# Halo chunks in three even pieces, logits per token tile, slab 4 earlier and a tenth cast slab in a trunk with a mixture of experts

## The chip, the cores and the metric

The kernel runs on all 8 cores of one Trainium2 chip. Every core takes 1,024 of the 8,192 tokens and streams all weights itself; the cores exchange nothing. The metric is the device time of the slowest core, in microseconds (us). Two runs of the kernel before gave 2722.58 and 2722.83 us, median 2722.7.

## The reference, cut to what matters

```python
def reference(x, ...):
    h = rmsnorm(x, norm_mix_g)                        # 8192 x 2048
    proj = h @ w_in                                   # 2048 -> 4096: u (1024), b, c, v (1024 each)
    y_a = multiscale_pool(u, w_pool, pool_scale)      # trailing means over 2, 4, 8, 16 tokens
    y_b = b * causal_conv3(c * v, conv_w)
    x = x + concat(y_a, y_b) @ w_out                  # 2048 -> 2048
    h2 = rmsnorm(x, norm_ffn_g)
    x = x + hierarchical_moe(h2, ...)                 # best of 4 groups, best 2 of its 8 experts
    return rmsnorm(x, norm_final_g)
# expert e on its tokens: (silu(xb @ w_gate[e]) * (xb @ w_up[e])) @ w_down[e]
# logits: h2 @ [w_router_group | w_router_expert], 36 columns; all weights arrive in float32
```

The weights of the 32 experts are 32 x 3 x 2048 x 1024 float32 numbers, 805 MB, and every core reads all of them.

## The kernel before, in words

Engines are programmed one by one and meet at semaphores. Nearly all of SBUF is one tensor, the arena, in which buffers are carved by hand; the PSUM banks are `pb0` to `pb7`. All weight transfers are issued by GpSimd (POOL), in an order written out in `pool_program`: they are cast from float32 to bf16 on the way. POOL stops at each wait, so what stands behind a wait is not issued before it.

**Input projection.** 32 chunks of 128 columns of `w_in`, four window buffers. A chunk multiplies 16 weight blocks of 128x128 by the 1,040 columns of `hT`: 1,024 tokens and 16 tokens of halo, which the pools and the convolution of chunks u, c and v need; b chunks need no halo. The columns are cut into A (512), B (512) and H (16), each in a PSUM bank. `pe_pieces` runs over A alone and then over B and H together (L666 to 670). ScalarE copies the pieces to float32 buffers `fb` (L804), VectorE pools, convolves and gates. Window n+4 is loaded when chunk n is done (L404).

**Output projection.** 32 jobs: four slices of 512 columns by eight token tiles, 16 matmuls of 512 columns a job (L690), on weights `w_out` that arrive in four transfers into two buffers. VectorE adds the result to x (L1179), TensorE transposes the new 128x512 block in float32 (L520), ScalarE copies it to `xT` (L856). After the second job of a slice TensorE multiplies the router weights with the whole `xT` of the slice before (`pe_logits`, L531: 36 output rows, 512 columns, both token halves). The last slice's logits come after all jobs; they are copied, transposed (L705), scaled and biased. Then come the routing on VectorE (`dve_route`, L1033 to 1074), ranks by matmuls (L712 to 716), the selection matrix S (L1115). In the last slice VectorE also makes the normalized tiles `h2` (L1029); all eight of them come before the routing.

**Experts.** Each weight matrix of an expert is two slabs, [128, 8192]: six slabs an expert (2 gate, 2 up, 2 down, in the order gate, up, gate, up, down, down), 192 in all. Slab n goes to ring buffer n mod 6 and is issued when slab n-6 has been read. TensorE gathers the expert's tokens (L591), multiplies by gate and up (L615), by down (L634), and spreads the result over all tokens (L560), which VectorE adds to x (L1107). Six ring buffers share memory with what came before: slab 0 with norm buffers, 1 with the windows, 2 with `fb`, 3 with the first half of `hT`, 4 with the second half of `hT` and then `xT`, 5 with the odd `w_out` buffer and then the router's scratch. So slab 4 waits for the last logits (`lgp`, L436) and slab 5 for the routing weights (`Wb`, L438).

**Cast slabs.** Some slabs are cast beforehand: `convert_early` (L373 to 379) copies a slab from float32 to bf16 inside HBM in four pieces of 32 rows (512 KB written, 1 MB read each). The slab's later load then reads 2 MB and not 4 MB. Before, nine slabs are treated so, numbers 6, 12, ..., 54, in 36 pieces. The first such load waits for all pieces (`d_early`, L367). Pieces go out between other transfers: 22 in the loop over the windows, 5 behind it, 6 behind the last `w_out` transfer, and 3 behind a wait for `d_g2`, the load of the norm's weights by SP (L329), which itself starts when 24 output jobs are done.

## Time and profile before

| | before |
|---|---|
| median of the runs | 2722.7 us |
| the profiled execution | 2725.98 us, span 2724.9 us (core 6, the slowest; the others 2712.2 to 2722.8) |
| busy share of the span | PE 75%, VectorE 38%, ScalarE 12%, GpSimd 5% |
| DMA queue of POOL | 36496 packets, 447.33 MB, 96.9% of 16 engines |
| HBM | 886.88 MB read, 27.26 MB written: 335 GB/s over the span |
| input projection, output projection | about 50 to 283 us, 283 to 420 us |
| first gate matmul of expert 0, of expert 31 | 443.1 us, 2622.9 us |

The profile shows one execution on its slowest core. Times inside it are microseconds from the start of the span. PE is TensorE, PEld its weight loads, DVE VectorE, ACT ScalarE, POOL GpSimd. MB are counted as written, so a cast slab's load and a plain one both count 2 MB; a plain one reads 4 MB.

### The profile page before, as it was taken

The numbers are of one execution on the slowest core, as the hardware profiler recorded it, in microseconds if no ns is written. First come the engines' busy times: TensorE is split into PE (matmuls) and PEld (weight loads), VectorE is DVE, ScalarE is ACT, GpSimd is POOL, SyncE is SP. The second block draws the span as 40 slices with busy tenths as digits, with TensorE's granted clock in tenths as the row PEclk, the third lists the DMA queues.
The fourth block names the chain that finished last, engine by engine and source line by source line (L and its number), as shares of the span: only waits on it lengthen the run. The fifth ranks groups of instructions, "written<-read, shape, count | busy, mean of one in ns | idle before, by whom it ended". The sixth has DMA issues, their size and how long they took to land.

```text
span 2724.9 us, 30747 instructions; the slowest of 8 cores (2712.2 to 2724.9 us)
## 1 busy us (share of the span) xinstructions
PE 2032.7 (75%) x11272; PEld 966.5 (35%) x11272; DVE 1032.7 (38%) x1485; ACT 313.5 (12%) x601; POOL 142.8 (5%) x273
## 2 busy tenths in 40 slices
PE   7999997877776777777676777667676776767764
PEld 3444444433333333333333333333333333323331
DVE  5442224444343343333333333333333333333336
ACT  4111222000000000000000000000000000000003
POOL 1111000000000000000000000000000000000000
PEclk9999998888888888877878887888878878878786
DMA  9999997999999999999999999999999999999996
GB/s 210 136 151 141 154 141 129 186 188 186 188 186 187 187 187 172 173 172 173 171 172 171 173 173 173 173 172 173 173 174 173 172 171 174 172 173 173 172 172 186
DMA packets 40560, 468.80 MB, mean 172 GB/s; under 512 B 5777, under 2 KB 8081, under 8 KB 12689
## 3 DMA queue, kind: packets, MB, share of 16 engines
q0 software_dynamic: 36496, 447.33, 96.9%
q1 hardware_dynamic: 3922, 19.52, 2.1%
q8 instruction: 96, 1.57, 0.2%
q14 instruction: 46, 0.38, 0.0%
HBM read 886.88 MB, written 27.26 MB: 335 GB/s over the span
## 4 chain that ended last, share of the span: by engine, by line
PE 63%; DVE 19%; issue 8%; another core or an unknown queue 7%; ACT 2%; DVEq 1%; DMA 0%; ACTq 0%; SPq 0%
PE pb L615 23%; DVE arena L1107 15%; PE pb L634 10%; PE pb L591 10%; PE pb L493 8%; PE pb L560 4%; PE pb L690 4%; DVE arena L1115 1%; ACT arena L811 1%; PE pb L749 1%; DVE arena L1200 1%; PE pb L571 1%; DVEq L1105 1%; PE pb L520 1%
## 5 line engine op out<-in xcount | busy, mean ns | idle before, releaser
L1107 DVE TENSOR_TENSOR arena<-pb,arena 128x512 f32<-128x512 f32 x992 | 648.1, 688 | 691.8 <-PE pb L560 650.3
L615 PE MATMUL pb<-arena 128*128 128x512 bf16 x2048 | 641.3, 483 | 95.1 <-DMA arena<-w_gate 77.5
L560 PE MATMUL pb<-arena 128*128 128x512 bf16 x992 | 415.2, 434 | 276.4 <-DVE arena L1107 274.7
L615 PEld LDWEIGHTS pb<-arena 128*128 128x128 bf16 x2048 | 242.8, 120 | 467.3 <-issue 352.1
L634 PE MATMUL pb<-arena 128*128 128x512 bf16 x1024 | 278.0, 433 | 126.5 <-DMA arena<-w_down 126.5
L1126 DVE TENSOR_SCALAR arena<-pb,arena 128x512 bf16<-128x512 f32 x124 | 93.1, 751 | 562.5 <-PE pb L634 562.5
L560 PEld LDWEIGHTS pb<-arena 128*128 128x128 bf16 x992 | 97.3, 98 | 577.5 <-issue 555.5
L591 PE MATMUL pb<-arena 128*128 128x128 bf16 x4096 | 283.7, 236 | 2.1 <-DVE arena L1115 2.1
L591 PEld LDWEIGHTS pb<-arena 128*128 128x128 bf16 x4096 | 275.3, 108 | 17.0 <-issue 2.2
L493 PE MATMUL pb<-arena 128*128 128x512 bf16 (+1 forms) x1408 | 235.2, 324 | 3.3 <-DVE arena L953 3.3
L634 PEld LDWEIGHTS pb<-arena 128*128 128x128 bf16 x1024 | 108.6, 109 | 271.5 <-issue 192.1
L493 PEld LDWEIGHTS pb<-arena 128*128 128x128 bf16 x1408 | 109.9, 97 | 127.1 <-issue 8.7
L876 ACT ACTIVATE arena<-pb 128x512 f32<-128x512 f32 x64 | 34.7, 595 | 1006.0 <-PE pb L615 1006.0
L822 ACT CAST arena<-pb 128x512 bf16<-128x512 f32 x128 | 74.9, 585 | 574.6 <-PE pb L591 574.6
L690 PE MATMUL pb<-arena 128*128 128x512 bf16 x512 | 117.2, 383 | 2.6 <-DVE arena L1017 2.6
L1200 DVE TENSOR_TENSOR arena<-pb,arena 128x512 bf16<-128x512 f32 x64 | 41.2, 686 | 154.8 <-PE pb L615 154.8
L571 PE MATMUL pb<-arena 128*128 128x128 bf16 x256 | 20.2, 224 | 90.4 <-DVE arena L1115 90.4
L811 ACT COPY arena<-pb 128x1024 bf16<-128x1024 bf16 x32 | 32.4, 1012 | 428.6 <-PE pb L571 428.6
L370 POOL DMA_DIRECT2D arena<-w_up x64 | 33.8, 528 | 708.8 <-PE pb L615 684.6
L690 PEld LDWEIGHTS pb<-arena 128*128 128x128 bf16 x512 | 50.4, 99 | 57.8 <-issue 5.3
L370 POOL DMA_DIRECT2D arena<-w_down x63 | 33.3, 529 | 707.1 <-PE pb L634 642.5
L370 POOL DMA_DIRECT2D arena<-w_gate x55 | 29.1, 528 | 623.2 <-PE pb L615 584.6
(110 smaller groups left out, 696.1 us busy)
## 6 DMA issues: line engine op xcount, KB each, us to landing
arena<-w_up POOLq DMA_DIRECT2D x64, 2048.0 KB, 66.2
arena<-w_down POOLq DMA_DIRECT2D x63, 2048.0 KB, 66.4
arena<-w_gate POOLq DMA_DIRECT2D x55, 2048.0 KB, 66.5
early<-w_gate POOLq DMA_DIRECT2D x36, 512.0 KB, 18.3
arena<-early POOLq DMA_DIRECT2D x9, 2048.0 KB, 58.2
arena<-w_in POOLq DMA_DIRECT2D x32, 512.0 KB, 13.3
arena<-xh SPq DMA_DIRECT2D x8, 1024.0 KB, 17.1
arena<-w_out POOLq DMA_DIRECT2D x4, 2048.0 KB, 21.3
```

Of the source, the lines that this page charges most:

```text
L370: h.dma_start(out=t.ring[b], in_=slab_source(t, n)).then_inc(s.d_ring[b], 16)
L493: ins = h.matmul(t.bk[bank_of((pc, n))][:, 0:hi - lo], lhsT=w[:, kk, :], rhs=t.hT[:, kk, lo:hi], start=(kk == 0), stop=(kk == KD - 1))
L560: h.matmul(t.bk[4 + job % 2], lhsT=t.ST[eb][:, i * P:(i + 1) * P], rhs=t.Yb[:, nb * 512:(nb + 1) * 512], start=True, stop=True).then_inc(s ...
L591: ins = h.matmul(t.bk[b][:, dk * P:(dk + 1) * P], lhsT=t.h2[:, i, c * P:(c + 1) * P], rhs=Se[:, i, :], start=(i == 0), stop=(i == NT - 1))
L615: ins = h.matmul(t.bk[b0 + nh], lhsT=t.XeT[:, kk, :], rhs=w[:, k8, nh * 512:(nh + 1) * 512], start=(kk == 0), stop=(kk == KD - 1))
L634: ins = h.matmul(t.bk[4 + job % 2], lhsT=t.hidT[:, c, :], rhs=w[:, c, nn * 512:(nn + 1) * 512], start=(c == 0), stop=(c == KH - 1))
L690: ins = h.matmul(t.bk[job % 3], lhsT=t.mixT[:, i, kk, :], rhs=t.wout[n % 2][:, kk, :], start=(kk == 0), stop=(kk == KD - 1))
L811: h.copy(out=t.ST[e % 2], in_=t.bkb[6]).then_inc(s.st, 1)
L822: h.copy(out=t.XeT[:, 4 * q:4 * q + 4, :], in_=t.bk[b].rearrange("p (k s) -> p k s", k=4)).then_inc(s.xe, 1)
L1107: h.tensor_tensor(out=x, in0=t.bk[4 + job % 2], in1=x, op=ALU.add).then_inc(s.xc, 1)
L1126: h.tensor_scalar(out=t.Yb[:, nb * 512:(nb + 1) * 512], in0=t.bk[4 + job % 2], scalar1=t.wslot[:, e:e + 1], scalar2=None, op0=ALU.mult).th ...
L1200: h.tensor_tensor(out=t.hid[:, nh * 512:(nh + 1) * 512], in0=t.bk[2 + nh], in1=t.sg[nh], op=ALU.mult).then_inc(s.hid, 1)
```

## The change

1. **Pieces.** For halo chunks from the fourth on, the 1,040 columns are cut into X (347), Y (347) and Z (346), run over together; chunks 0 to 2 and b chunks stay as they are. The three take turns in the six banks.
2. **Logits per token tile.** `pe_logits` is now called for each of the 32 jobs, two jobs behind: the transposed block is the stationary operand, the 36 router columns stream, and the result has tokens on partitions, so that the transposes at L705 and their copies are gone. `xT` holds one block (2 KB a partition) outside slab 4's buffer.
3. **Router.** The scratch moves from slab 5's buffer to the space of the even `w_out` buffer. VectorE makes the last two `h2` tiles after the selection matrix and not before the routing; the first two gathers run over six tiles and then over the last two (`pe_first_gather`).
4. **Slabs.** Slab 4 is issued right behind the last `w_out` transfer; slab 5 waits for the 32nd job, its squares and the last logits, not for `Wb`. Ten slabs are cast beforehand, numbers 12, 18, ..., 66, in 40 pieces.

The diff, cut:

```diff
-NPRE = 9
-PRE_SLAB = {6 * (k + 1): k for k in range(NPRE)}
+NPRE = 10
+PRE_SLAB = {6 * (k + 2): k for k in range(NPRE)}
...
-PIECES = {"A": (HALO, HALO + 512), "B": (HALO + 512, TX), "H": (0, HALO)}
+PIECES = {"A": (HALO, HALO + 512), "B": (HALO + 512, TX), "H": (0, HALO),
+          "X": (0, 347), "Y": (347, 694), "Z": (694, TX)}
...
+def late_pieces(n):
+
+    if n < EARLY:
+        return ("B", "H")
+    return ("A", "B") if CHUNKS[n][0] == "b" else ("X", "Y", "Z")
...
     load_wout(h, t, s, 3)
-    convert_early(h, t, s, EARLY_AT[32] + 5, EARLY_AT[32] + 11)
+    load_slab(h, t, s, 4)
+    convert_early(h, t, s, EARLY_AT[32] + 5, EARLY_AT[32] + 9)
     h.wait_ge(s.d_g2, 16)
-    convert_early(h, t, s, EARLY_AT[32] + 11, PRE_PIECES)
-
-    h.wait_ge(s.lgp, 4)
-    load_slab(h, t, s, 4)
-    h.wait_ge(s.Wb, 1)
+    convert_early(h, t, s, EARLY_AT[32] + 9, EARLY_AT[32] + 16)
+
+    h.wait_ge(s.op, 32)
+    h.wait_ge(s.sq2, 32)
+    h.wait_ge(s.lgp, 32)
     load_slab(h, t, s, 5)
+    convert_early(h, t, s, EARLY_AT[32] + 16, PRE_PIECES)
...
-def pe_logits(h, t, s, n):
-
-    h.wait_ge(s.xT, NT * (n + 1))
+def pe_logits(h, t, s, job):
+
+    n, i = job // NT, job % NT
+    h.wait_ge(s.xT, job + 1)
     ins = None
     for c in range(4):
-        for half in range(2):
-            ins = h.matmul(t.bk[5][64 * half:64 * half + 36, :], lhsT=t.wr[:, 4 * n + c, :], rhs=t.xT[:, half, c, :],
-                           start=(n == 0 and c == 0), stop=(n == 3 and c == 3))
+        ins = h.matmul(t.bk[5][:, i * 36:(i + 1) * 36], lhsT=t.xT[:, c, :], rhs=t.wr[:, 4 * n + c, :],
+                       start=(job == 0 and c == 0), stop=(job == 31 and c == 3))
     ins.then_inc(s.lgp, 1)
...
+def pe_first_gather(h, t, s, q, tiles):
+    b = 4 + ROT_OF[("g", 0, q)] % 2
+    ins = None
+    for dk in range(4):
+        c = 4 * q + dk
+        for i in tiles:
+            ins = h.matmul(t.bk[b][:, dk * P:(dk + 1) * P], lhsT=t.h2[:, i, c * P:(c + 1) * P], rhs=t.S[:, i, :],
+                           start=(i == 0 and dk == 0), stop=(i == NT - 1 and dk == 3))
+    return ins
...
-        if i == 1 and n >= 1:
-            pe_logits(h, t, s, n - 1)
+        if job >= 2:
+            pe_logits(h, t, s, job - 2)
         if job >= 1:
             pe_slice_transposes(h, t, s, job - 1)
+    pe_logits(h, t, s, 30)
     pe_slice_transposes(h, t, s, 31)
-    pe_logits(h, t, s, 3)
+    pe_logits(h, t, s, 31)
...
-    h.wait_ge(s.h2, NT)
-    h.wait_ge(s.S, 1)
-    pe_gather(h, t, s, 0, 0)
-    pe_gather(h, t, s, 0, 1)
+    h.wait_ge(s.S, 1)
+    h.wait_ge(s.lgTd, 1)
+    h.wait_ge(s.h2, NT - 2)
+    for q in range(2):
+        pe_first_gather(h, t, s, q, range(NT - 2))
+    h.wait_ge(s.h2, NT)
+    for q in range(2):
+        pe_first_gather(h, t, s, q, range(NT - 2, NT)).then_inc(s.gp, 1)
...
-        if i == 0 and n >= 1:
-            h.wait_ge(s.lgp, n)
-        h.copy(out=t.xT[:, i // 4, :, (i % 4) * P:(i % 4 + 1) * P],
-               in_=t.bk[3 + job % 2].rearrange("p (c t) -> p c t", c=4)).then_inc(s.xT, 1)
+        if job >= 1:
+            h.wait_ge(s.lgp, job)
+        h.copy(out=t.xT, in_=t.bk[3 + job % 2].rearrange("p (c t) -> p c t", c=4)).then_inc(s.xT, 1)
...
-    dve_h2(h, t, s, NT - 2)
-    dve_h2(h, t, s, NT - 1)
+    dve_recip2(h, t, s, NT - 2)
+    dve_recip2(h, t, s, NT - 1)
     dve_route(h, t, s)
     h.wait_ge(s.rank, 1)
     dve_select(h, t, s, 0)
+    dve_h2(h, t, s, NT - 2)
+    dve_h2(h, t, s, NT - 1)
     dve_weights(h, t, s)
```

POOL's queue from the end of the projection to the first slab of expert 1, before (`early<-` are pieces, 16x16384 being 32 rows of a slab; `[waits ...]` names semaphores):

```order
L355 DMA arena<-w_out 128x8192 [waits op]
L378 DMA early<-w_gate 16x16384 x6
L378 DMA early<-w_gate 16x16384 [waits d_g2]
L378 DMA early<-w_gate 16x16384 x2
L370 DMA arena<-w_down 128x8192 [waits lgp]
L370 DMA arena<-w_down 128x8192 [waits Wb]
L368 DMA arena<-early 128x8192 [waits gu,d_early]
```

and now:

```order
L365 DMA arena<-w_out 128x8192 [waits op]
L380 DMA arena<-w_down 128x8192
L388 DMA early<-w_gate 16x16384 x4
L388 DMA early<-w_gate 16x16384 [waits d_g2]
L388 DMA early<-w_gate 16x16384 x6
L380 DMA arena<-w_down 128x8192 [waits op,sq2,lgp]
L388 DMA early<-w_gate 16x16384 x2
L380 DMA arena<-w_gate 128x8192 [waits gu]
```

Slab 4 has moved ahead of the pieces, slab 5 waits for other semaphores, there are thirteen pieces where there were nine, and slab 6 is a plain load.

TensorE from the end of the output projection to expert 0's first matmuls, before:

```order
L690 MATMUL pb<-arena 128x512 x16
L520 MATMUL pb<-arena 128x128 x8
L531 MATMUL pb<-arena 36x512 x8
L705 MATMUL pb<-arena 128x36 x8
L712 MATMUL pb<-arena 128x256
...
L591 MATMUL pb<-arena 128x128 x64
L615 MATMUL pb<-arena 128x512 x32
```

and now:

```order
L715 MATMUL pb<-arena 128x512 x16
L543 MATMUL pb<-arena 128x36 x4
L532 MATMUL pb<-arena 128x128 x4
L543 MATMUL pb<-arena 128x36 x4
L532 MATMUL pb<-arena 128x128 x4
L543 MATMUL pb<-arena 128x36 x4
L728 MATMUL pb<-arena 128x256
...
L614 MATMUL pb<-arena 128x128 x64
L638 MATMUL pb<-arena 128x512 x32
```

The logits stand between the transposes, four short matmuls at a time, and the router's transposes are gone.

## Rows read from the trace of the kernel before

**Rows 1.** The page: a costly group: busy, mean ns, idle before, releaser.
```profile
L634 PE MATMUL pb<-arena 128*128 128x512 bf16 x1024 | 278.0, 433 | 126.5 <-DMA arena<-w_down 126.5
```

**Rows 2.** Chain of waits: start, us; first gate matmuls of experts 5, 9, 11, 31.
```profile
742.00 3.61 PE pb L615 x16
...
1009.67 3.61 PE pb L615 x16
...
1155.01 3.61 PE pb L615 x16
...
2622.88 3.61 PE pb L615 x16
```

**Rows 3.** Stretches: us, busy by engine, granted clock, DMA share, GB/s.
```profile
410.00:415.00 5.00, 5.00 (x27) 2.53 (x25) 4.29 (x5) 1.30 (x4) 0.00 (x0) 1.00 0.02 3
```

**Rows 4.** Timeline of POOL, 280 to 520 us: start, us, instruction, idle before.
```profile
316.13 0.55 POOL L370 DMA_DIRECT2D arena<-w_up  x1
350.44 0.53 POOL L355 DMA_DIRECT2D arena<-w_out  x1 [33.76 <-PE pb L690]
350.95 2.91 POOL L378 DMA_DIRECT2D early<-w_gate  x6
398.78 1.45 POOL L378 DMA_DIRECT2D early<-w_gate  x3 [44.91 <-DMA arena<-g]
426.24 0.56 POOL L370 DMA_DIRECT2D arena<-w_down  x1 [26.01 <-PE pb L531]
440.53 0.53 POOL L370 DMA_DIRECT2D arena<-w_down  x1 [13.73 <-issue]
447.36 0.53 POOL L368 DMA_DIRECT2D arena<-early  x1 [6.30 <-PE pb L615]
```

**Rows 5.** L370 around 316 us: slab 3, issue to landing.
```profile
DMA to landing us min/median/max: 36.3/36.3/36.3
```

**Rows 6.** L378, 350 to 360 us: six pieces, issue to landing.
```profile
DMA to landing us min/median/max: 21.6/31.6/43.0
```

**Rows 7.** L378, 398 to 400 us: three pieces, issue to landing.
```profile
DMA to landing us min/median/max: 5.3/9.5/13.5
```

**Rows 8.** L370, 420 to 445 us: slabs 4 and 5, issue to landing.
```profile
DMA to landing us min/median/max: 16.5/16.8/17.1
```

**Rows 9.** L368, 440 to 450 us: slab 6, cast beforehand, issue to landing.
```profile
DMA to landing us min/median/max: 17.3/17.3/17.3
```

**Rows 10.** Timeline of POOL, 0 to 283 us: windows 24 to 26, at three chunks' ends.
```profile
200.42 0.55 POOL L351 DMA_DIRECT2D arena<-w_in  x1 [6.25 <-PE pb L493]
...
207.73 0.55 POOL L351 DMA_DIRECT2D arena<-w_in  x1 [6.26 <-PE pb L493]
...
214.62 0.55 POOL L351 DMA_DIRECT2D arena<-w_in  x1 [5.85 <-PE pb L493]
```

**Rows 11.** L351: all 32 windows, issue to landing.
```profile
DMA to landing us min/median/max: 5.6/13.3/19.4
```

**Rows 12.** Timeline of all engines, 395 to 490 us: start, us, instruction, idle before.
```profile
412.05 3.62 PE L690 MATMUL pb<-arena 128*128 128x512 bf16 x16
...
415.94 3.62 PE L690 MATMUL pb<-arena 128*128 128x512 bf16 x16
...
422.06 3.63 PE L531 MATMUL pb<-arena 128*36 128x512 f32 x16 [0.82 <-ACT arena L856]
...
425.86 2.35 DVE L1029 SCALAR_TENSOR_TENSOR arena<-arena 128x2048 bf16<-128x2048 f32 x1 [0.17 <-DVE arena L1024]
...
427.11 0.45 PE L705 MATMUL pb<-arena 36*128 36x36 f32 x8 [1.42 <-ACT arena L861]
...
428.13 0.51 DVE L1040 TENSOR_TENSOR arena<-pb,arena 128x144 f32<-128x144 f32 x2
...
437.30 4.99 PE L591 MATMUL pb<-arena 128*128 128x128 bf16 x64 [2.08 <-DVE arena L1115]
...
443.12 7.07 PE L615 MATMUL pb<-arena 128*128 128x512 bf16 x32 [0.82 <-ACT arena L822]
```

More of the change, by code:

```diff
@@ L81, in last_piece @@
 def last_piece(n):
-    return PJ_COUNT[("H", n)] if ("H", n) in PJ_COUNT else PJ_COUNT[("B", n)]
+    return PJ_COUNT[(late_pieces(n)[-1], n)]
 def bank_of(w):
@@ L692, in pe_program @@
         ins.then_inc(s.op, 1)
-        if i == 1 and n >= 1:
-            pe_logits(h, t, s, n - 1)
+        if job >= 2:
+            pe_logits(h, t, s, job - 2)
         if job >= 1:
             pe_slice_transposes(h, t, s, job - 1)
+    pe_logits(h, t, s, 30)
     pe_slice_transposes(h, t, s, 31)
-    pe_logits(h, t, s, 3)
-    h.wait_ge(s.lgTa, 2)
-    for half in range(2):
-        ins = None
-        for i in range(4):
-            ins = h.transpose(t.bk[6 + half][:, i * 36:(i + 1) * 36],
-                              t.lgT[64 * half:64 * half + 36, i * P:(i + 1) * P],
-                              t.ident_f[64 * half:64 * half + 36, 64 * half:64 * half + 36])
-        ins.then_inc(s.lgt, 1)
+    pe_logits(h, t, s, 31)
     h.wait_ge(s.Abf, 1)
-    h.matmul(t.bk[5][:, 0:NT * NE], lhsT=t.tri_b, rhs=t.Abf.rearrange("p i e -> p (i e)"), start=True, stop=False)
+    h.matmul(t.bk[6][:, 0:NT * NE], lhsT=t.tri_b, rhs=t.Abf.rearrange("p i e -> p (i e)"), start=True, stop=False)
     ins = None
@@ L794, in act_piece @@
     h.wait_ge(s.pj, PJ_COUNT[(pc, n)])
-    if pc == "A" and n >= 4:
+    if pc in ("A", "X") and n >= 4:
         kind, j = CHUNKS[n - 4]
@@ L833, in act_program @@
     for n in range(32):
[L834 to L838 removed]
+        for pc in late_pieces(n):
+            act_piece(h, t, s, n, pc)
     h.wait_ge(s.pj, PJ_ALL)
@@ L853, in act_program @@
         h.wait_ge(s.tf, job + 1)
[L854 to L857 removed]
+        if job >= 1:
+            h.wait_ge(s.lgp, job)
+        h.copy(out=t.xT, in_=t.bk[3 + job % 2].rearrange("p (c t) -> p c t", c=4)).then_inc(s.xT, 1)
     act_root(h, t, s, NT - 1)
[L859 to L862 removed]
+    h.wait_ge(s.rt, 3)
     h.activation(out=t.gexp, in_=t.gsh, func=AF.Exp).then_inc(s.gexp, 1)
[L864 removed]
+    h.wait_ge(s.rt, 11)
     h.activation(out=t.ed, in_=t.dlt, func=AF.Exp).then_inc(s.ed, 1)
+    h.wait_ge(s.gexp, 1)
+    h.wait_ge(s.ed, 1)
     for q in range(4):
@@ L1036, in dve_route @@
     wide = lambda ap_, n: ap_.unsqueeze(2).to_broadcast([P, NT, n])
-    half = lambda ap_, k: ap_[:, 4 * k:4 * k + 4, :]
-    for k in range(2):
-        h.wait_ge(s.lgt, k + 1)
-        h.tensor_tensor(out=half(t.lg, k), in0=t.bk[6 + k][:, 0:144].rearrange("p (i n) -> p i n", i=4),
-                        in1=t.rstd[:, 10 + 4 * k:14 + 4 * k].unsqueeze(2).to_broadcast([P, 4, 36]),
-                        op=ALU.mult).then_inc(s.rt, 1)
-    h.wait_ge(s.rt, 2)
+    h.wait_ge(s.lgp, 32)
+    h.wait_ge(s.rstd2, NT)
+    h.tensor_tensor(out=t.lg, in0=t.bk[5][:, 0:NT * 36].rearrange("p (i n) -> p i n", i=NT),
+                    in1=wide(t.rstd[:, 10:10 + NT], 36), op=ALU.mult).then_inc(s.rt, 1)
+    h.wait_ge(s.rt, 1)
     h.tensor_tensor(out=t.lg, in0=t.lg, in1=t.br.unsqueeze(1).to_broadcast([P, NT, 36]), op=ALU.add).then_inc(s.lgTd, 1)
```

87 lines of the change are left out of this document (42 added, 45 removed).

## The prediction

> **What bounds the kernel now.** I read the page first. TensorE is busy for 75% of the span, no other engine for more than 38%, but POOL's DMA queue fills 96.9% of its 16 engines. In the experts TensorE waits for weights: all 126.5 us of idle time before the down matmuls end with a `w_down` transfer [rows 1]. The chain of waits gives the pace: from expert 11 to expert 31 the first gate matmul starts every (2622.88 - 1155.01)/20 = 73.4 us [rows 2], six plain slabs of **12.23 us** each. From expert 5 to expert 9, where one slab in six was cast beforehand, it is (1009.67 - 742.00)/4 = 66.9 us, so such a slab saves **6.5 us** and costs 5.8. The queue is never dry there, so **the end is set by the queue: its work, plus the time that it stands empty.** TensorE's speed counts only where it keeps the queue empty. The stretches show where that is: from 410 to 415 us the DMA share is 0.02 while TensorE is fully busy [rows 3].
>
> POOL's timeline with the landings [rows 4 to 9] gives the queue's own clock. Slab 3 lands at 316.13 + 36.3 = 352.4. The six pieces land from 350.95 + 21.6 = 372.6 to 353.4 + 43.0 = 396.4, 4.8 us apart. POOL is released by the load of `g` at 398.3; three pieces land from 404.1 to 413.2, 4.6 apart. Then nothing: slab 4 is issued at 426.24 and lands at 442.7, slab 5 at 440.53 and 457.6, slab 6 at 447.36 and 464.7. A piece costs **4.65 us**, the mean of the two pitches weighted to the undisturbed one. From 352.4 to 464.7 are 112.3 us. The work in them is `w_out` 12.2, nine pieces 41.9, `g` 2 (396.4 to 398.3), slabs 4 and 5 24.5, slab 6 5.8, together 86.4. So **25.9 us are lost** to an empty or restarting queue.
>
> **The queue after the change.** The same stretch holds `w_out` 12.2, slab 4 12.2, thirteen pieces 60.5, `g` 2, slab 5 12.2 and slab 6 12.2 (now plain), 111.3. I add 2 for two restarts, behind a late `w_out` and behind the wait for `g` (after that wait the first of three pieces took 5.3 from issue, where 4.6 is the pitch). Slab 6 lands at 352.4 + 113.3 = 465.7, **1.0 later** than before. Behind it stand ten cast slabs where there were eight: 2 x 6.5 = **13.0 less**. The sum is -12.0. The same by causes: 23.9 of lost time filled, against 18.6 for four pieces and 6.5 given back by the tenth cast slab.
>
> Before 352.4 I take the queue as it was: it has the same items, it works without a break, and windows are only asked for earlier. Behind slab 6 the order is the same and the queue stays fed. The tail behind the last slab has the same work.
>
> **Does the cover hold?** The filling works if four issues come before the queue runs dry. They hang on TensorE.
>
> *Projection.* A chunk with halo takes 207.73 - 200.42 = 7.31, one without 6.89 for 32 matmuls of 512 columns [rows 10], 0.215 each. Three even pieces stream 1,040 columns 16 times, 6.93 at 2.4 GHz, plus some 2 ns for each matmul: 7.05. That is 0.26 on 21 chunks, 5.5. At worst it gives nothing, if short matmuls expose their weight loads. But windows land up to 19.4 after issue [rows 11], set by a full queue that gets no faster; with 4.8 less elapsed and three chunks (21.2) of lead, up to 3 are lost in one wait. I take 3.5, so the output projection starts at about 279.5 and not 283.0. ScalarE has three copies behind a chunk of 7 us, and banks return after two chunks and not three: covered. As the queue covers the projection, these 3.5 us are worth nothing by themselves.
>
> *Output projection.* A job takes 415.94 - 412.05 = 3.89 [rows 12], 3.45 for its matmuls and 0.44 for four float32 transposes, 0.11 each. Logits cost 3.5 a slice before: 16 matmuls of 512 columns in 3.63 [rows 12]. Now a job has four float32 matmuls of 36 columns on a stationary operand of 128 float32 columns. The old ones took about 4 cycles a column at 2.4 GHz, both halves side by side, in two passes; so the streaming floor is 4 x 36 x 4 cycles, **0.24 us** a job. Each of the eight passes needs its weights loaded: the eight router transposes (L705), with 36 columns and the same 128-column load, start 0.22/7 = 32 ns apart, in two row halves that overlap, so 63 ns at most for each load: 8 x 0.063 = **0.50**. If a load costs as much as a transpose, 8 x 0.11 = **0.88**. I take 0.50, as L705 has the same load and nearly the same stream. The last job's matmuls then end at T = 279.5 + 124.5 + 15 = 419.0, against 415.94 + 3.62 = 419.6 before: no change.
>
> *Tail.* The last logits are done at T + 4.1 (two transposes, two copies of 0.6, two logits). VectorE has one `h2` tile of 2.35 less two others in front, so the routing starts at T + 4.6 and not, as before, 8.6 behind (428.13). It takes the same 9.2 to the first gather (437.30); then come two `h2` tiles, 5.0, the last 16 gathers and a copy, 2.4. The first gate matmul is at T + 21.2 = 440.2, against 443.1. It reads slab 0 and lets slab 6 go at 444.4.
>
> *The four issues.* Job 16 ends at 279.5 + 16 x 4.39 = 349.7, 2.7 before the queue is dry at 352.4. SP starts `g` behind job 24; before that was at 283.0 + 24 x 3.89 + 2 x 3.5 = 383.4 and `g` was there at 398.3, now it starts at 384.9 and is there near 399, when slab 4 and four pieces have just drained (396.5). Slab 5 is issued at 423 while pieces last to 432. Slab 6 goes out at 444.4 while the last two pieces last to 454. So the new order leaves only the restarts.
>
> On this price the Trainium skill speaks against the change. TensorE: Matmul & The Clock Gate says under LDWEIGHTS (loading the stationary operand) that a load takes its columns divided by 1.2 ns, and under Weight-path perf modes that the fast load is off for float32. By that page eight loads of 128 columns would take an estimated 0.86 us a job, and the sum would be about -6. The trace's L705 transposes, 63 ns or less for such a load, speak against it; no row shows full 128-row loads with so short a stream.
>
> **Rivals.**
>
> *A. Exposed float32 loads, 0.88 a job.* T = 430. Slab 3 is followed by `w_out` only from 356 (3.5 lost more), `g` arrives near 404 (5 lost in all), slab 5 goes out at 435, still in time. Slab 6 lands at about 472: gain 13 - 7 = 6, **2717**. For it: each transpose takes 0.11, twice its stream of 53 ns. Against: a float32 transpose may stream at half rate, which explains the 0.11 without any load.
>
> *B. The same mechanism further on, slower than before.* Load (0.14, what its record lasts) and stream serialized: 8 x 0.17 = 1.37 a job. T = 445, 41 us of logits. Slab 5 goes out at 451, the queue has run dry at 434, and `g` has come 14 late. Slab 6 lands near 486 and the result is +8, **2731**. It decides from about 1.1 us a job. Against: the first 64 gathers (L591, 128 columns) start 0.078 apart with a weight load each, so loads and streams overlap [rows 12].
>
> *C. No change: the queue isn't the bound that I take it for.* The ring is full when the experts start, so the first ones are bound by TensorE and VectorE; should part of the 13 come back as waits of another kind, or neighbours' HBM traffic take what one core's fuller queue wins, the time is **2722**. Against: all late waits for weights, and steady 12.23 us a slab.
>
> *D. More than the sum.* Pieces cheaper than 4.65: where they alternate with windows, a pair takes 7.3 us at most, 3.7 each. Thirteen times 0.5 and no restart make **2704**.
>
> **How the numbers follow.** The profiled execution took 2725.98, 3.3 above the median; the sum gives 2714.0 for it and **2710.7** for the median of 2722.7: I predict **2711**. My forecast (2706 to 2716, logits between 0.24 and 0.6 a job, pieces 4.3 to 5.0) has 0.70, A 0.10, B 0.04, C 0.08, D 0.08. The range 2701 to 2721 holds the forecast, A and most of D, with 2 to 3 for the scatter that the profile shows against the runs; B and C lie outside. A change of over 2% is 54 us, about what a measurement of this kernel can tell from no change here; no case reaches it. Faster by over 2%: 0.01. Within 2%: 0.98. Slower by over 2%: 0.01.
>
> **What would show it.** DMA share near 1 from 350 to 450 us, where 410 to 425 was empty. Slab 4 issued directly behind `w_out`, near 350, slab 5 near 423, slab 6 near 444 and landing near 466. Halo chunks of 7.05. Four logits matmuls between two jobs, with jobs 4.4 apart (4.8 is A). First gate matmul at about 440 and the last expert's about 12 earlier than 2622.9. The forecast is wrong if the queue stands empty after 352 for more than some 4 us, if a piece takes over 5 us, or if the pace of a plain slab leaves 12.2.

## Result: 0.26% slower

| | before | after |
|---|---|---|
| median of the runs, taken on one chip | 2723.53 us (13 runs) | 2734.24 us (14 runs) |
| after over before | | **1.0026, 95% interval 1.0014 to 1.0039** |
| profiled execution | 2725.98 us | 2732.66 us, span 2731.6 us |

The change costs about 7 us, where a gain of 12 was predicted. The ratios here and below leave disturbed executions out, the medians don't. Chips differ by 1% (the kernel before took 2723 us on one and 2751 us on two others), so kernels of different chips are compared by their ratio to the kernel before on the same chip.

The chain of waits of the kernel after (start, us, of expert 31's first gate matmul, 2622.88 before in [rows 2]):

```profile
2629.44 3.40 PE pb L638 x15
```

The page of the kernel after, its busy line and the group of the down matmuls, to be read against [rows 1]:

```profile
PE 2012.2 (74%) x11299; PEld 1017.5 (37%) x11456; DVE 1033.0 (38%) x1484; ACT 310.2 (11%) x599; POOL 144.6 (5%) x277
...
L657 PE MATMUL pb<-arena 128*128 128x512 bf16 x961 | 268.3, 434 | 133.9 <-DMA arena<-w_down 127.0
```

The experts still wait for weights, as before: the end is set by the queue. POOL's timeline of the kernel after, 280 to 520 us (start, us, instruction, idle before), answers to [rows 4]:

```profile
319.03 0.55 POOL L380 DMA_DIRECT2D arena<-w_up  x1
356.39 0.53 POOL L365 DMA_DIRECT2D arena<-w_out  x1 [36.82 <-PE pb L715]
356.91 0.55 POOL L380 DMA_DIRECT2D arena<-w_down  x1
357.43 1.98 POOL L388 DMA_DIRECT2D early<-w_gate  x4
408.51 3.45 POOL L388 DMA_DIRECT2D early<-w_gate  x7 [49.10 <-DMA arena<-g]
438.63 0.56 POOL L380 DMA_DIRECT2D arena<-w_down  x1 [26.66 <-PE pb L543]
439.19 0.98 POOL L388 DMA_DIRECT2D early<-w_gate  x2
458.98 0.56 POOL L380 DMA_DIRECT2D arena<-w_gate  x1 [18.82 <-PE pb L638]
```

The landings, from L365's answer at 356 us (`w_out`), L388's at 357 to 360 (four pieces), L388's at 408 to 412 (seven), and L380's at 458 to 460 (slab 6), answering to [rows 6, 7, 9]:

```profile
DMA to landing us min/median/max: 16.1/16.1/16.1
```
```profile
DMA to landing us min/median/max: 33.8/40.7/47.6
```
```profile
DMA to landing us min/median/max: 8.5/22.3/33.6
```
```profile
DMA to landing us min/median/max: 21.1/21.1/21.1
```

With slab 3 (35.4 from issue), slab 4 (29.9), slab 5 (19.6) and the last pieces (23.5 and 28.5) this gives the queue's clock, step by step against the prediction:

| step | lands at | took | predicted | more |
|---|---|---|---|---|
| slab 3 | 354.4 | | 352.4 | |
| `w_out` | 372.5 | 18.1 | 12.2 + 1 | 4.9 |
| slab 4 | 386.8 | 14.3 | 12.2 | 2.1 |
| four pieces | 406.4 | 19.6 | 18.6 | 1.0 |
| `g`, seven pieces | 445.1 | 38.7 | 32.6 + 2 + 1 | 3.1 |
| slab 5 | 458.2 | 13.1 | 12.2 | 0.9 |
| two pieces | 468.2 | 10.0 | 9.3 | 0.7 |
| slab 6 | 480.1 | 11.9 | 12.2 | -0.3 |
| slab 3 to slab 6 | | 125.7 | 113.3 | 12.4 |

Slab 6 lands 14.4 later than the predicted 465.7. Behind it the span lasts 2731.6 - 480.1 = 2251.5, against 2724.9 - 464.7 = 2260.2 before: 8.7 less where 13.0 were predicted, 4.3 more. The two make the whole miss: 2732.7 measured and 2714.0 predicted for the profiled execution. On these two cores the 4.3 are 3.4 between slabs 6 and 72 (9.6 less where 13.0 were predicted) and 1.8 behind slab 190, less 0.9 in between.

The stretches of the kernel after (us, busy by engine, granted clock, DMA share, GB/s) show the main hole, which lies behind slab 3 and no longer at 410 to 415 [rows 3]:

```profile
350.00:355.00 5.00, 4.95 (x30) 3.03 (x29) 0.69 (x1) 1.21 (x3) 0.00 (x0) 1.00 0.48 95
355.00:358.00 3.00, 3.00 (x21) 2.15 (x20) 0.69 (x1) 0.72 (x2) 1.61 (x4) 1.00 0.05 8
358.00:410.00 52.00, 51.68 (x303) 32.19 (x308) 9.00 (x15) 13.26 (x35) 2.90 (x7) 1.00 0.93 142
410.00:415.00 5.00, 5.00 (x31) 3.05 (x30) 3.44 (x5) 1.57 (x5) 1.89 (x4) 1.00 0.92 105
```

TensorE is fully busy there and late: job 16, which releases `w_out`, ends near 356.4 and not at the predicted 349.7. The timeline of all engines of the kernel after, 290 to 300 us, shows why:

```profile
290.67 3.62 PE L715 MATMUL pb<-arena 128*128 128x512 bf16 x16
...
293.91 1.08 PEld L543 LDWEIGHTS pb<-arena 128*128 128x128 f32 x8
294.12 0.98 PE L543 MATMUL pb<-arena 128*128 128x36 f32 x8
...
294.82 0.51 PEld L532 LDWEIGHTS pb<-arena 128*128 128x128 f32 x4
...
295.41 3.62 PE L715 MATMUL pb<-arena 128*128 128x512 bf16 x15
```

A job lasts 295.41 - 290.67 = 4.74 us where it took 3.89 [rows 12]: the logits cost **0.85**, in eight passes of 36 columns whose loads of 128 float32 columns fill 1.08 us of the load side.

### The profile page after: what moved, and what is told of

It is laid out like the page before. It is cut to its first block, busy times and chain, and to the rows that moved or that the text cites. A ratio compares the mean times of both kernels' runs of the same rounds, so it can differ in the third digit from the quotient of the medians.

```text
span 2731.6 us, 30997 instructions; the slowest of 8 cores (2723.9 to 2731.6 us)
## 1 busy us (share of the span) xinstructions
PE 2012.2 (74%) x11299; PEld 1017.5 (37%) x11456; DVE 1033.0 (38%) x1484; ACT 310.2 (11%) x599; POOL 144.6 (5%) x277
## 4 chain that ended last, share of the span: by engine, by line
PE 62%; DVE 18%; issue 9%; another core or an unknown queue 7%; ACT 2%; DMA 1%; DVEq 1%; ACTq 0%; SPq 0%; POOLq 0%
PE pb L638 22%; DVE arena L1124 15%; PE pb L657 10%; PE pb L603 10%; PE pb L505 8%; PE pb L572 4%; PE pb L715 4%; DVE arena L1132 1%; ACT arena L833 1%; PE pb L769 1%; PE pb L543 1%; DVE arena L1220 1%; DMA arena<-w_in 1%; PE pb L583 1%
## 5 line engine op out<-in xcount | busy, mean ns | idle before, releaser
L1124 DVE TENSOR_TENSOR arena<-pb,arena 128x512 f32<-128x512 f32 x992 | 648.6, 687 | 679.9 <-PE pb L572 638.2
L638 PE MATMUL pb<-arena 128*128 128x512 bf16 x2015 | 629.0, 481 | 96.1 <-DMA arena<-w_gate 74.6
L572 PE MATMUL pb<-arena 128*128 128x512 bf16 x961 | 404.4, 437 | 289.3 <-DVE arena L1124 287.1
L638 PEld LDWEIGHTS pb<-arena 128*128 128x128 bf16 x2048 | 242.0, 120 | 456.7 <-issue 337.9
L657 PE MATMUL pb<-arena 128*128 128x512 bf16 x961 | 268.3, 434 | 133.9 <-DMA arena<-w_down 127.0
L572 PEld LDWEIGHTS pb<-arena 128*128 128x128 bf16 x992 | 97.4, 98 | 579.5 <-issue 557.5
L603 PE MATMUL pb<-arena 128*128 128x128 bf16 x4032 | 277.4, 236 | 0.0
L603 PEld LDWEIGHTS pb<-arena 128*128 128x128 bf16 x4032 | 269.6, 107 | 14.9
L505 PE MATMUL pb<-arena 128*128 128x347 bf16 (+3 forms) x1396 | 229.8, 324 | 8.2 <-DVE arena L970 3.6
L657 PEld LDWEIGHTS pb<-arena 128*128 128x128 bf16 x1024 | 109.0, 110 | 273.8 <-issue 196.2
L505 PEld LDWEIGHTS pb<-arena 128*128 128x128 bf16 x1408 | 133.8, 98 | 103.0 <-issue 12.9
L715 PE MATMUL pb<-arena 128*128 128x512 bf16 x496 | 112.4, 379 | 3.5 <-DVE arena L1034 2.6
L583 PE MATMUL pb<-arena 128*128 128x128 bf16 x256 | 20.8, 228 | 90.8 <-DVE arena L1132 90.8
L380 POOL DMA_DIRECT2D arena<-w_up x64 | 33.8, 528 | 706.8 <-PE pb L638 683.7
L715 PEld LDWEIGHTS pb<-arena 128*128 128x128 bf16 x512 | 50.0, 98 | 56.5 <-issue 3.1
L380 POOL DMA_DIRECT2D arena<-w_down x63 | 33.3, 529 | 698.5 <-PE pb L657 635.9
L1196 DVE TENSOR_TENSOR arena<-pb,arena 128x512 f32<-128x512 f32 x32 | 22.1, 692 | 109.7 <-PE pb L715 109.7
```

The costliest lines, as they stand in the source:

```text
L380: h.dma_start(out=t.ring[b], in_=slab_source(t, n)).then_inc(s.d_ring[b], 16)
L505: ins = h.matmul(t.bk[bank_of((pc, n))][:, 0:hi - lo], lhsT=w[:, kk, :], rhs=t.hT[:, kk, lo:hi], start=(kk == 0), stop=(kk == KD - 1))
L572: h.matmul(t.bk[4 + job % 2], lhsT=t.ST[eb][:, i * P:(i + 1) * P], rhs=t.Yb[:, nb * 512:(nb + 1) * 512], start=True, stop=True).then_inc(s ...
L603: ins = h.matmul(t.bk[b][:, dk * P:(dk + 1) * P], lhsT=t.h2[:, i, c * P:(c + 1) * P], rhs=Se[:, i, :], start=(i == 0), stop=(i == NT - 1))
L638: ins = h.matmul(t.bk[b0 + nh], lhsT=t.XeT[:, kk, :], rhs=w[:, k8, nh * 512:(nh + 1) * 512], start=(kk == 0), stop=(kk == KD - 1))
L657: ins = h.matmul(t.bk[4 + job % 2], lhsT=t.hidT[:, c, :], rhs=w[:, c, nn * 512:(nn + 1) * 512], start=(c == 0), stop=(c == KH - 1))
```

## The experiments

Where nothing else is said the edit is to the changed kernel. The letters of the theories are used in the expectations: Q, long logits and real queue prices let the queue fall behind; P, the even pieces cost; T, the tenth cast slab costs more than it gives; W, nine are better once the logits are short; G, the restart behind `g` costs; M, TensorE's own readiness sets the issues; N and E, even pieces alone are worth nothing or something (in experiments 2 and 3 E says that the loss lies in the experts); L, the long logits alone cost the forecast gain, and a tenth slab pays once they are short; S, scatter. "Slab 3 to 6", "6 to 72" and so on are the times between landings, means over the eight cores, worked out from the issue and landing of each core's transfers.

**1. The old pieces back.**

```diff
-    return ("A", "B") if CHUNKS[n][0] == "b" else ("X", "Y", "Z")
+    return ("A", "B") if CHUNKS[n][0] == "b" else ("A", "B", "H")
```

> The changed kernel with the old pieces A, B and H on every halo chunk; all else as changed. Theory Q (the end is set by the POOL queue: slab 6 lands 15.4 us later than before because the output projection is longer, and two more cast slabs stand behind it): chunks go back from 7.14 to 7.31, but the 2.5 us that TensorE waits for banks behind the pooled matmuls and the 1.2 us for a window go too, so the projection ends within 1 us of where it does now and the time is that of the changed kernel, ratio to the kernel before 1.002 to 1.004. Rival P (the even pieces and their later copies are what made it slow): the loss is gone, ratio 0.999 or less.

Ratio 1.0063 [1.0039, 1.0086]. The loss stays, so the even pieces aren't its cause: P falls. The ratio lies above the 1.002 to 1.004 that Q expected; the changed kernel wasn't run on this chip, so whether the old pieces cost something here is open.

**2. A quarter of the logits.** One of the four matmuls of `pe_logits` is left.

> The changed kernel with one of the four logits matmuls of a job (left out: three quarters of the logits' contraction, so the routing differs). Theory Q: a job takes 4.1 and not 4.74 us, job 16 ends near 349, the load of g is there near 396, slab 5 goes out near 420, slab 6 is issued near 441 and lands near 466 and not 480; the time falls by 13 to 16 us, to 2717 to 2720, ratio 0.997 to 0.999. Rival E (the loss is in the experts: the tenth cast slab and a fuller queue cost there what they win before): the logits' length does not matter and the ratio stays at 1.002 to 1.004.

Q's time missed. The two executions that can be compared, too few for a ratio, took 2765.2 and 2777.9 us, against a median of 2751.2 for the kernel before on this chip; 13 to 16 us less than the changed kernel were expected. POOL's issues on core 4 of the first:

```profile
431.07 0.56 POOL L380 DMA_DIRECT2D arena<-w_down  x1 [17.63 <-PE pb L542]
...
451.08 0.56 POOL L380 DMA_DIRECT2D arena<-w_gate  x1 [18.48 <-PE pb L637]
```

Slabs 5 and 6 are issued some 14 earlier than with all logits on a chip of the same speed (428 to 432 and 447 to 452 over the cores, against 441 to 447 and 462 to 466 in experiment 9), but slab 6 lands at 477 to 484, 120.0 behind slab 3, and not at the expected 466. That is 5 less than in experiment 9, and 3 less than the 122.7 of experiment 1 on this same chip: the queue's own work is longer than I had summed.

**3. The queue fed without a break.** Slab 4 ahead of `w_out`, and no wait for `g`:

```diff
     load_slab(h, t, s, 3)
+    load_slab(h, t, s, 4)
     h.wait_ge(s.op, 16)
     load_wout(h, t, s, 3)
-    load_slab(h, t, s, 4)
-    convert_early(h, t, s, EARLY_AT[32] + 5, EARLY_AT[32] + 9)
-    h.wait_ge(s.d_g2, 16)
-    convert_early(h, t, s, EARLY_AT[32] + 9, EARLY_AT[32] + 16)
+    convert_early(h, t, s, EARLY_AT[32] + 5, EARLY_AT[32] + 16)
```

> The changed kernel with slab 4 issued with slab 3, ahead of the last w_out transfer, and the eleven pieces behind that transfer in one run without the wait for g. Theory Q: the two gaps (18.0 us from slab 3 to w_out, 9.0 from the fourth piece to the fifth) close, some 10 us; slab 6 is then bound by its issue at 459 and lands near 471 and not 480; ratio to before 0.999 to 1.001, time 2722 to 2726. Rival E: no change, 1.002 to 1.004. If g is late behind the pieces, the h2 tiles and slab 5 move back and less is won.

Ratio 1.0074 [1.0049, 1.0098], a miss. Instead of POOL, VectorE now waits for `g`. Its waits on core 4, 360 to 500 us (line, us in total, times, longest), and then the answer for L339, the load of `g` issued at 396.8:

```profile
DVE arena L1046 <- DMA arena<-g: 19.4, 1, 19.4
```
```profile
DMA to landing us min/median/max: 34.2/34.2/34.2
```

It lands 34.2 after its issue, with eleven pieces put in POOL's queue ahead of it. The `h2` tiles come late, the banks of the last jobs with them, and slab 5 goes out at 456.7. So the wait for `g` isn't idle caution: it keeps the queue short enough for `g` to get through.

**4. Nine cast slabs.**

```diff
-NPRE = 10
+NPRE = 9
...
-    convert_early(h, t, s, EARLY_AT[32] + 9, EARLY_AT[32] + 16)
+    convert_early(h, t, s, EARLY_AT[32] + 9, EARLY_AT[32] + 12)
...
-    convert_early(h, t, s, EARLY_AT[32] + 16, PRE_PIECES)
+    convert_early(h, t, s, EARLY_AT[32] + 12, PRE_PIECES)
```

> The changed kernel with nine cast slabs (12 to 60) in 36 pieces: 4, 3 and 2 at the three places where there were 4, 7 and 2. Theory Q: four pieces less are 18.6 us less in the queue, but slab 5 cannot go out before 438.6, so the queue stands empty instead and slab 6 lands only 3 to 4 us earlier; one cast slab less behind it costs 6.5; time within 1 to 4 us above the changed kernel, ratio 1.003 to 1.005. Rival T (the tenth slab is what costs, its 12 us of queue work come out in full): 6 to 12 us less than the changed kernel, ratio 0.998 to 1.000.

Ratio 1.0042 [1.0025, 1.006]: no better, T falls.

**5. The two kernels on a second chip**, as a base for what follows.

> The changed kernel once more, beside the others of this call. Both theories: ratio to the kernel before 1.001 to 1.004, slab 6 landing some 15 us later than in the kernel before on the same chip.

> The kernel before, profiled on the same chip as the others of this call, so that landings can be compared. Both theories: its own time, slab 6 landing 111 us behind slab 3 (on the first chip 352.4 and 464.7).

Changed: 1.0036 [1.0012, 1.0059], the loss once more. Slab 3 to 6 took 123.6 in the changed kernel and 106.8 in the kernel before; 6 to 72 took 752.5 with ten cast slabs behind slab 6 and 764.4 with eight.

**6. Short logits.** Two blocks of `xT` side by side in two column halves on the router weights, as before the change, but for each pair of tiles; `xT` has a second block, and the four transposes and two copies behind the last logits are back. Nothing else differs from the changed kernel.

```diff
-        ins = h.matmul(t.bk[5][:, i * 36:(i + 1) * 36], lhsT=t.xT[:, c, :], rhs=t.wr[:, 4 * n + c, :],
-                       start=(job == 0 and c == 0), stop=(job == 31 and c == 3))
+        for half in range(2):
+            ins = h.matmul(t.bk[5][64 * half:64 * half + 36, k * P:(k + 1) * P], lhsT=t.wr[:, 4 * n + c, :],
+                           rhs=(t.xT, t.xT1)[half][:, c, :], start=(pair == 0 and c == 0),
+                           stop=(pair == 15 and c == 3))
```

> The changed kernel with the logits of two token tiles side by side: router weights stationary (36 columns), the two transposed blocks streaming in two column halves, copies and transposes of the logits at the end as in the kernel before; ten cast slabs as changed. TensorE needs 0.43 and not 0.90 us a job: job 24 ends some 11 us earlier, slab 6 is issued near 449 and not 459. Theory W (the queue is overfull: thirteen pieces at 4.8, plain slabs behind pieces at 13 to 14, and a restart of some 5 behind the wait for g, which lands only when the queue has drained): slab 6 still lands 118 to 122 us behind slab 3, only the gap before the last w_out transfer closes, so 1 to 5 us less than the changed kernel, ratio 1.000 to 1.003. Rival L (the longer logits alone cost the forecast gain): all of it comes back, 10 to 14 us less than the changed kernel, ratio 0.997 or less.

Ratio **0.9997** [0.9971, 1.0022]. Its timeline on core 6 shows one group of logits for two jobs:

```profile
323.12 3.62 PE L719 MATMUL pb<-arena 128*128 128x512 bf16 x16
326.67 1.07 PE L546 MATMUL pb<-arena 128*36 128x128 f32 x16
...
332.05 3.62 PE L719 MATMUL pb<-arena 128*128 128x512 bf16 x16
```

Two jobs take 332.05 - 323.12 = 8.93, which is 1.15 more than 2 x 3.89: **0.58** a job for the same work. The ratio is 0.0039 below the changed kernel's, the size of its loss, though here the two intervals overlap; experiments 8 and 9 repeat the comparison. The logits are then near the 0.50 of the prediction, but the 12 us that the change was to gain don't come back: L, which expected 0.997 or less, falls, and W comes nearest.

**7. Short logits and nine cast slabs.** Experiments 6 and 4 together.

> As the paired logits, with nine cast slabs (12 to 60) in 36 pieces, 4, 3 and 2 at the three places. Theory W: now TensorE and the queue meet: four pieces less take some 19 us out of the queue, slab 5 is issued near 425 when it has just drained, and slab 6, issued near 449, lands near 463 to 468 and not 480; less 4.8 for the cast slab that is missing behind it: 8 to 13 us less than with ten, ratio 0.994 to 0.998, faster than both kernels. Rival L: the tenth slab is worth having once TensorE is quick, so nine are slower than ten by 3 to 6 us.

Ratio 1.0020 [0.9982, 1.0058], no gain over ten: W, which expected 0.994 to 0.998, falls by little, as the interval is wide. Slab 3 to 6 is 113.2, but 6 to 72 rises to 759.7.

**8. `g` in POOL's own queue.** Three kernels: with short logits and ten cast slabs, with short logits and nine, and with the change's logits and ten. The diff is that of the third; in the first two one piece, and not two, goes ahead of `g`. The second has nine pieces left, one ahead of `g` and eight behind it; the two behind slab 5 that its expectation names aren't in it.

```diff
-    h.wait_ge(s.op, 24)
-    h.dma_start(out=t.g2b, in_=t.g2.partition_broadcast(P)).then_inc(s.d_g2, 16)
...
-    convert_early(h, t, s, EARLY_AT[32] + 5, EARLY_AT[32] + 9)
-    h.wait_ge(s.d_g2, 16)
-    convert_early(h, t, s, EARLY_AT[32] + 9, EARLY_AT[32] + 16)
+    convert_early(h, t, s, EARLY_AT[32] + 5, EARLY_AT[32] + 7)
+    h.wait_ge(s.op, 24)
+    h.dma_start(out=t.g2b, in_=t.g2.partition_broadcast(P)).then_inc(s.d_g2, 16)
+    convert_early(h, t, s, EARLY_AT[32] + 7, EARLY_AT[32] + 16)
```

> Edit: the paired logits of e7_pair (router weights stationary, two token tiles side by side), ten cast slabs, and g is no longer loaded in SP's queue with POOL waiting for it to land: POOL waits for output projection 24, issues g in its own queue behind one piece, and goes on with ten pieces, slab 5 and two pieces. Theory G (POOL's wait for g lets its queue run dry, and the restart costs about 5 us: in the changed kernel the last piece before it lands at 406.5 and the first after it at 417.1, 10.6 apart where the pitch is 4.8): slab 6 lands 4 to 7 us earlier than in e7_pair, near 471 instead of 476 to 478, 115 to 117 us behind slab 3 where e7_pair had 121; ratio to before 0.997 to 0.999. Theory M (TensorE's readiness to let slabs 5 and 6 go, 430 and 452 us, sets the end; the queue would stand idle later instead): slab 6 stays within 2 us of e7_pair's and the ratio within 0.001 of its 0.9997.

> Edit: e9_pair_gq with nine cast slabs instead of ten (one piece ahead of g, eight behind it, slab 5, two pieces). It tells whether a tenth slab pays its price when the queue is fed without a break. Theory G: two pieces less take 9.6 us out of the queue, but slab 6 can't be issued before TensorE gives its buffer free at 448 to 452 and then has one plain slab or less ahead of it: it lands at 462 to 469, 3 to 8 us earlier than in e9_pair_gq, and the lost cast slab costs 5.5 later: ratio 0.997 to 1.000, within 0.001 of e9_pair_gq's. Theory Q (the queue alone sets the end, a cast slab costs 9.6 and an hour later gives 5.5 plus the 4.8 of slab 6's own pieces): ratio 0.001 to 0.002 above e9_pair_gq's only if its slab 6 doesn't land earlier.

> Edit: the changed kernel with one thing changed, the load of g: POOL waits for output projection 24, issues it in its own queue behind two pieces, and goes on with nine pieces without waiting for it to land. Its logits stay as changed. Theory G: slab 6 lands 3 to 5 us earlier than in the changed kernel on this chip (s3 to slab 6 about 119 where it was 123.6), ratio to before about 1.001 (0.9995 to 1.002), that is some 0.0015 below the changed kernel's 1.0026 to 1.0036. Theory M (slab 5 is issued late because job 32's successor work on TensorE is late, at 438, and slab 6 at 459; these set the end): slab 6 lands at 478 to 480 as before and the ratio stays at 1.0026 to 1.0036.

Ratios 1.0006 [0.9994, 1.0019], 0.9985 [0.9971, 0.9999] and 1.0045 [1.0029, 1.0062]. G's gain doesn't come, as the gap moves instead of closing; what a restart costs by itself is therefore not shown. Slab 3 to 6 is 124.4 in the first, where G expected 115 to 117. POOL's timeline of the third, core 6:

```profile
357.78 1.01 POOL L385 DMA_DIRECT2D early<-w_gate  x2
394.67 0.57 POOL L442 DMA_DIRECT2D arena<-g  x1 [35.88 <-PE pb L713]
395.23 4.51 POOL L385 DMA_DIRECT2D early<-w_gate  x9
```

POOL now waits for job 24 until 394.67, and the second piece (37.1 from its issue at 358.3) lands at 395.4, so the queue has run dry again. `g` lands 6.7 behind its issue, at 401.4, and the next piece at 395.2 + 10.8 = 406.0. From piece to piece these are 10.6, the same as in the changed kernel (406.4 to 408.51 + 8.5 = 417.0). Slab 3 to 6 is 125.4, no less. The first and the third differ in the logits and in one piece ahead of `g`, and their ratios again by 0.0039, here with intervals apart.

In the second, slab 6 is held by TensorE. Its POOL timeline on core 1:

```profile
391.74 3.96 POOL L387 DMA_DIRECT2D early<-w_gate  x8
431.62 0.56 POOL L379 DMA_DIRECT2D arena<-w_down  x1 [35.92 <-PE pb L544]
453.00 0.54 POOL L379 DMA_DIRECT2D arena<-w_gate  x1 [20.81 <-PE pb L640]
```

Slab 5 (16.8 from issue) lands at 448.4, 4.6 before slab 6 is asked for; slab 6 takes 16.2. With ten slabs the queue is late at that point, in this kernel, which has no pieces behind slab 5, TensorE is. So M holds there, and part of what the missing pieces save can't be used.

**9. Even pieces alone**, in the kernel before, then three kernels once more on one chip.

> Edit: the kernel before with the first part of the change alone: halo chunks from the fourth on cut into X (347), Y (347) and Z (346) instead of A (512), B (512) and H (16). Logits, queue order and nine cast slabs with the first in place of slab 6 stay as before. Theory N (the 0.17 us that an even chunk saves is given back, since TensorE waits 2.5 us twice for a bank behind the pooled matmuls and 1.2 us three times for a window in the changed kernel's projection): the first of the last three w_out transfers goes out within 1 us of before's 283.0, the last at 350 to 351, slab 6 within 1 us of 464.7, ratio 0.9995 to 1.0005. Theory E (even pieces do save some 3 us of TensorE, and the kernel before can use them, since its queue stands empty for TensorE from 413 to 426): w_out goes out near 280, slab 4 some 3 us earlier, near 423, and slab 6 too: ratio 0.9985 to 0.9992.

Ratio 0.9999 [0.9978, 1.002], N. POOL asks for `w_out` at 285.49 and 351.29 on the slowest core, for slab 4 at 427.09, so nothing got earlier there; the means of the cores, 283.9 and 350.1, are within 0.7 of the 283.7 and 350.8 of the kernel before on the first chip. TensorE's waits in the projection, 60 to 300 us, core 4, with the even pieces alone (line waited for, us in total, times, longest):

```profile
PE pb L499 <- DVE arena L996: 2.5, 2, 1.4
PE pb L499 <- ACT arena L812: 0.3, 1, 0.3
PE pb L513 <- DVE arena L996: 0.3, 1, 0.3
```

and of the kernel before:

```profile
PE pb L507 <- DVE arena L991: 0.3, 1, 0.3
```

The pieces of a halo chunk now take three of the six banks in turn and not two, and the banks of the pooled matmuls come back too late for them. L513 here and L507 there are the pooled matmuls, whose wait of 0.3 is the same in both. At the pieces' own line, L499 (L493 before), the kernel before waits for no bank, so the new wait takes 2.5 of what shorter chunks save.

> Edit: none, the changed kernel once more, for a comparison on one chip with e14_pair_again and e15_pair_gq_nine_again. All theories: ratio 1.002 to 1.004. Theory Q (long logits act through the queue behind slab 3): means over the cores, slab 3 to slab 6 123 to 126 us, which is the larger part of the difference to e14_pair_again. Theory S (they act elsewhere or the rest is scatter): slab 3 to slab 6 within 3 us of e14_pair_again's, and the timed difference comes out smaller than 0.0039, or lies behind slab 6.

> Edit: none against e7_pair (paired logits, ten cast slabs, load of g as in the change). Theory Q: ratio 0.999 to 1.000, slab 3 to slab 6 118 to 121 us. Theory S: ratio 1.000 to 1.002, since part of the 0.0039 was scatter.

> Edit: none against e10_pair_gq_nine (paired logits, nine cast slabs, POOL issues g itself). If its gain over the kernel before is real: ratio 0.9975 to 0.9995 with an interval below 1, slab 3 to slab 6 about 112 us, which is 9 less than e14_pair_again, and about 5.5 more between slabs 6 and 72. If it isn't: 0.9995 to 1.001.

Ratios 1.0031 [1.0003, 1.0059], 0.9999 [0.9973, 1.0026], 0.9993 [0.9967, 1.0018]. The means of the cores, in us:

| kernel | slab 3 | 3 to 6 | 6 to 72 | 72 to 190 | the rest | span |
|---|---|---|---|---|---|---|
| before, first chip | 352.3 | 111.3 | 760.7 | 1440.6 | 53.3 | 2718.3 |
| changed, profile of the result | 353.6 | 124.9 | 751.0 | 1441.2 | 55.9 | 2726.6 |
| changed, third time | 359.3 | 125.3 | 760.7 | 1454.6 | 54.9 | 2754.9 |
| short logits, ten | 360.7 | 122.1 | 756.1 | 1453.2 | 53.8 | 2745.9 |
| short logits, nine, `g` by POOL | 359.4 | 111.5 | 766.9 | 1455.9 | 54.4 | 2748.2 |

The last three rows are of one chip. Of the 9.0 between the changed kernel and the one with short logits, 3.2 lie between slabs 3 and 6, 4.6 between 6 and 72, spread over the experts (1.2 in the first, -0.2 to 0.9 in each of the others), 1.1 in the rest, 1.4 in 72 to 190, and -1.4 before slab 3. The same pair in experiment 8 gave 7.4, with 1.0, 3.8, 1.2, 0.2 and 1.0; the pair of experiments 5 and 6, on the four cores that can be compared, gave 2.1, of which 1.9 lie between slabs 3 and 6 and nothing behind slab 6. So the long logits cost 9 to 11 us by the ratios: three pairs give 0.0032 to 0.0039, one of them with intervals apart. The queue between slabs 3 and 6 holds 1 to 3 of it, and where the rest arises is open.

The last kernel, with nine cast slabs, is level with the kernel before or 0.1% faster (0.9985 and 0.9993, the second interval holds 1). A version that clearly beats the kernel before wasn't found.

## Why the prediction was wrong

**The mechanism.** That the queue sets the end, that slab 4 can follow `w_out` directly, that slab 6 is issued before the queue runs dry, and that a plain slab keeps its 12.2: this came as predicted (72 to 190 takes 1440.6 and 1441.2, 12.21 a slab). For slab 5 the cover failed on three of the eight cores, where it was issued 0.9 to 2.8 us after the last piece had landed; on the core of the tables it came 6.5 before. For the rest it is the sizes of terms that failed, six of them below; the largest are the price of the logits and the prices of the queue. By place, 2.0 of the 18.7 us of the miss lie before slab 3, 12.4 between slabs 3 and 6 and 4.3 behind; by cause, the experiments give 9 to 11 of them to the logits.

**Logits: 0.50 taken, 0.85 measured.** This is rival A's price (0.88), and its times are close: `w_out` 356 (356.4), `g` 404 (408.5 for POOL's release), slab 5 435 (438.6). The step that failed took L705's 63 ns for "the same load". L705's passes overlap in two row halves and so say little about full 128-row loads. The price that would have served is that of the float32 transposes, 0.11 with a 128-column load each; I had put it down to a slow stream. Eight passes at 0.85 are 0.106 each. The Trainium skill (TensorE: Matmul & The Clock Gate, LDWEIGHTS and Weight-path perf modes) gives columns / 1.2 ns with the fast load off for float32, an estimated 0.107 a pass; the trace agrees, and this was the rule to follow.

**Projection: 3.5 taken, nothing measured.** `w_out` goes out at 283.3 where 279.5 was predicted and 283.0 was the time before. The last halo chunk in the view of [rows 10] did get shorter. POOL's timeline of the kernel after, at the same three windows:

```profile
200.58 0.55 POOL L361 DMA_DIRECT2D arena<-w_in  x1 [6.09 <-PE pb L505]
...
207.72 0.55 POOL L361 DMA_DIRECT2D arena<-w_in  x1 [6.09 <-PE pb L505]
...
214.62 0.55 POOL L361 DMA_DIRECT2D arena<-w_in  x1 [5.86 <-PE pb L505]
```

7.14 where it was 7.31 (7.05 was predicted), so 21 chunks give 3.6. All of it is lost, 2.5 to the banks (as in experiment 9) and 1.2 to a window on this core. TensorE's waits of the kernel after, 60 to 283 us:

```profile
PE pb L505 <- DVE arena L1008: 2.5, 2, 1.4
PE pb L505 <- DMA arena<-w_in: 1.2, 1, 1.2
```

"Banks return after two chunks and not three: covered" was checked for ScalarE's copies, not for the pooled matmuls, which wait for VectorE in the same banks. With logits and projection, T, the end of the last job's matmuls, is 431.6 and not 419.0: 3.8 from the start, 8.8 from the jobs.

**Queue prices: 113.3 taken, 125.7 measured.** The table above has them. 4.9 is the late `w_out` and its restart: it is issued 2.0 after the queue is dry and lands 16.1 later. The kernel before had shown this price: its last `w_out`, issued at 350.44 and 16.2 from issue to landing, landed 14.3 behind slab 3 though the queue wasn't dry, and the sum gave it 12.2. 4.4 are slabs 4 and 5 at 14.3 and 13.1 and the pieces (4.7 to 5.0), less 0.3 for slab 6. Slabs 4 and 5 cost more than the 12.2 of the experts' steady pace; why is open, for slab 4 follows `w_out` directly, and slab 6, right behind two pieces, took 11.9. 3.1 more are `g`: from 406.4 to 417.0 the queue does one piece's work in 10.6. So part of the 25.9 us that I called lost in the kernel before was real work that I had priced too low, and that filling a gap can't recover. Experiment 2 says the same from the other side: with the issues 14 earlier, slab 3 to 6 is still 120.

**A cast slab: 6.5 taken, about 5.5 measured.** The 66.9 of experts 5 to 9 was a favourable stretch of one core. In the means over eight cores of the kernel after, an expert with a cast slab takes 67.0 to 67.9 from the second on (mean 67.7) and one without 72.5 to 74.3 (mean 73.3): 5.6 apart. Two more of them gave 9.7 (result), 11.9 (experiment 5), and, against the even pieces alone on the same chip, 11.3 and 7.5 (first and third kernel of experiment 8): 3.8 to 6.0 each. Of the 13.0, 1 to 5 are gone.

**Behind slab 190: nothing taken, 2.6 measured** (53.3 and 55.9 in the table, 1.6 on the chip of experiment 5). The prediction gave the end the same work without a reason for the same time; the cause is open.

**Tail of the router: T + 21.2 taken, T + 23.4 measured.** The timeline of all engines of the kernel after, 429 to 462 us:

```profile
433.77 1.05 PE L543 MATMUL pb<-arena 128*128 128x36 f32 x8 [0.88 <-ACT arena L875]
...
436.17 1.89 PE L543 MATMUL pb<-arena 128*128 128x36 f32 x8 [0.88 <-ACT arena L875]
...
438.24 0.46 DVE L1058 TENSOR_TENSOR arena<-pb,arena 128x288 f32<-128x288 f32 x1 [1.85 <-PE pb L543]
...
447.57 6.38 PE L614 MATMUL pb<-arena 128*128 128x128 bf16 x64 [2.29 <-DVE arena L1132]
...
455.03 6.85 PE L638 MATMUL pb<-arena 128*128 128x512 bf16 x31 [1.08 <-ACT arena L844]
```

The last logits end at 438.06, T + 6.4 where T + 4.1 was taken. Each of the last two blocks makes TensorE wait 0.9 for the copy, and while TensorE stands partly idle the granted clock falls (0.67 on average from 434 to 440, between its two levels of 1.2 and 2.4 GHz): the same eight passes take 1.89 and not 0.98. From there on the tail takes what was summed.

**The rivals.** B's result (2731) is nearest. Its place was right, long logits and then a late queue, but its price of 1.37 a job wasn't reached, and slab 6 was not issued as late as it had it. The predicted time had no case in which several small terms, each taken at its favourable side, miss together: 0.35 a job, 3.5, some 8 of queue prices and 3 of cast slabs. D's 2704 counts only the thirteen times 0.5; the 2 for restarts, which it names too, isn't in it.
